# Block outputs stored by an indirect transfer that skips empty slots, with all y rows set once under the merge

## What was changed

Each block's output is now stored by an indirect transfer: slot p of block t goes to row 128 t + p if it holds a token, and to a row out of bounds, which is skipped, if it is empty. The row numbers are made on VectorE in the routing. In the loop of rounds the column of row numbers is copied to a fixed place first, since the block number is a register there. Rows that are not stored must still hold finite numbers, so all 136 blocks of `y_rows` are filled, by two transfers of 68 blocks each that ScalarE issues when attention is done, ahead of the merge; the earlier fill of blocks 80 to 135 is gone.

```diff
@@ -269,6 +269,7 @@
         rows = sb("rows", [P, (PARTS + RING) * ROUNDS], I32)
         ends = sb("ends", [P, 4], I32)
         idx = sb("idx", [P, 4], I32)
+        put = nc.alloc_sbuf_tensor_at("put", [P, MAXB + LOOP], I32, offset=at["wrt"])
         xg = sb("xg", [P, 2, D])
         xgT = sb("xgT", [P, 2, NC, P])
         moe_from = len(pool)
@@ -494,7 +495,7 @@
             nc.gpsimd.memset(xg[:], 0.0).then_inc(S("tile_set"), 1)
             pool_.wait_ge(S("tab_ready"), 1)
             pool_.wait_ge(S("tile_set"), 6)
-            pool_.wait_ge(S("y_tail_set"), 16)
+            pool_.wait_ge(S("y_set"), 32)
 
 
             def gather(t, b):
@@ -506,13 +507,11 @@
                 pool_.indirect_dma_start(xgs[b], None, hn_rows, bass.IndirectOffsetOnAxis(idx[:, b:b + 1], 0),
                                          bounds_check=T - 1, oob_is_err=False).then_inc(S(f"gathered{b}"), 16)
 
-            def store_y(t, b):
-
-                pool_.wait_ge(S("ya"), t + 1)
-                pool_.wait_ge(S("yd"), t + 1)
+            def store_y(t, b, row_of):
+
                 pool_.nop().then_inc(S("pool_turn"), 1)
-                pool_.dma_start(y_blocks[bass.ds(t, 1)].rearrange("a p d -> (a p) d"), yb[:, b, :])\
-                    .then_inc(S(f"stored{b}"), 16)
+                pool_.indirect_dma_start(y_rows, bass.IndirectOffsetOnAxis(row_of, 0), yb[:, b, :], None,
+                                         bounds_check=MAXB * P - 1, oob_is_err=False).then_inc(S(f"stored{b}"), 16)
 
             def gather_pairs(i):
 
@@ -525,7 +524,6 @@
                                              bounds_check=MAXB * P - 1, oob_is_err=False)\
                         .then_inc(S(f"ld_y{i % 2}" if n % TOPK < TOPK // 2 else f"gathered{2 + i % 2}"), 16)
 
-            y_blocks = y_rows.rearrange("(b p) d -> b p d", p=P)
             gather(0, 0)
             gather(1, 1)
             pool_.wait_ge(S("xd"), 1)
@@ -541,14 +539,20 @@
                     gather(t + AHEAD, (t + AHEAD) % 4)
                 elif t >= MAIN - 2:
                     gather(t + 4, t % 2)
-                store_y(t, t % 2)
+                pool_.wait_ge(S("ya"), t + 1)
+                pool_.wait_ge(S("yd"), t + 1)
+                store_y(t, t % 2, put[:, t:t + 1])
             pool_.wait_ge(S("ends_ready"), 1)
             rounds = pool_.value_load(ends[0:1, 0:1], min_val=1, max_val=ROUNDS)
             with pool_.Fori(0, rounds) as m:
                 for k in range(LOOP):
                     t = LOOP * m + (MAIN + k)
                     pool_.wait_ge(S("xt_ready"), t + 3)
-                    store_y(t, k)
+                    pool_.wait_ge(S("ya"), t + 1)
+                    pool_.wait_ge(S("yd"), t + 1)
+                    nc.gpsimd.tensor_copy(put[:, MAXB + k:MAXB + k + 1], put[:, bass.ds(t, 1)]).then_inc(S("put_taken"), 1)
+                    pool_.wait_ge(S("put_taken"), LOOP * m + (k + 1))
+                    store_y(t, k, put[:, MAXB + k:MAXB + k + 1])
                     gather(t + 4, k)
             steps = pool_.snap(LOOP * rounds + MAIN)
             for k in range(2):
@@ -588,9 +592,6 @@
                 act.wait_ge(S("u_ready"), k + 1)
                 f(ublk[:, :, k, :], psum[:, 2 + k % 2, 0:SSM].rearrange("p (g c) -> p g c", c=CH), ACT.Copy)\
                     .then_inc(S("u_taken"), 1)
-
-            act.dma_start(y_rows.rearrange("(b p) d -> p b d", p=P)[:, MAIN:MAXB, :], bcast(const[:, 0:D], 1, MAXB - MAIN))\
-                .then_inc(S("y_tail_set"), 16)
 
             for q in range(4):
                 act.wait_ge(S("Ut_ready"), q + 1)
@@ -690,6 +691,9 @@
 
 
             act.wait_ge(S("O_taken"), 2 * HEADS)
+            y_parts = y_rows.rearrange("(b p) d -> p b d", p=P)
+            for lo, hi in ((0, MAXB // 2), (MAXB // 2, MAXB)):
+                act.dma_start(y_parts[:, lo:hi, :], bcast(const[:, 0:D], 1, hi - lo)).then_inc(S("y_set"), 16)
 
             def weights_hi(f_):
                 act.wait_ge(S(f"ld_m{f_ % 2}"), 16 * (f_ // 2 + 1))
@@ -1466,6 +1470,11 @@
             own.wait()
             own.add(v.scalar_tensor_tensor(out=tab[:, 0:MAXB], in0=psum[:, 2, 0:MAXB], scalar=-1.0, in1=empty[:],
                                            op0=ALU.add, op1=ALU.add))
+            own.wait()
+            tsc(empty[:], empty[:], float(MAXB * P // SKIP + 1), ALU.mult, const[:, C_COL:C_COL + 1], ALU.add)
+            own.wait()
+            own.add(v.scalar_tensor_tensor(out=put[:, 0:MAXB], in0=iota[:], scalar=float(P), in1=empty[:],
+                                           op0=ALU.mult, op1=ALU.add))
             own.add(v.tensor_copy(pair_row[:], dst[:, 0].rearrange("p i k -> p (i k)")))
             own.add(v.tensor_copy(pair_gate[:], dst[:, 1].rearrange("p i k -> p (i k)")))
             own.wait()
```

## The computation

```python
def moe(xn, ...):
    ...
    _, top_idx = lax.top_k(masked, TOP_K)            # 8 of 64 experts for each token
    top_w = jnp.take_along_axis(scores, top_idx, axis=-1)
    top_w = top_w / jnp.sum(top_w, axis=-1, keepdims=True) * ROUTED_SCALE
    ...
    def expert_step(acc, ew):
        wg, wu, wd, g = ew
        hid = jax.nn.silu(xf @ wg) * (xf @ wu)
        return acc + (hid * g[:, None]) @ wd, None
    routed, _ = lax.scan(expert_step, jnp.zeros_like(xf), (...))
    ...
```

## Where the time went without the edit

| | |
|---|---|
| time, median of 3 (range) | 1674.32 us (1673.51 to 1677.72) |
| the profiled execution: its own time, span | 1685.19 us, 1683.5 us |
| TensorE busy, over the span | 1548.5 us (92%) |
| VectorE, ScalarE, GpSimd busy | 791.1, 442.5, 239.2 us |
| HBM read, written | 241.09 MB, 89.13 MB |
| the 82 block stores: first and last issued, one issue | 991.4 and 1510.2 us, 0.57 us |
| one indirect transfer on GpSimd: issue | 1.03 us |
| a cast on GpSimd and the wait for it | 0.2 us, 0.85 us |
| merge weights: issued, then used by ScalarE (third chunk) | 497.2 us, 514.3 us |

### One profiled run, no edit

One profiled execution on the slowest core, in us unless ns is written; L12 is line 12 of the kernel. 1 busy time (PEld: TensorE's weight loads), 2 busy tenths in 40 slices (PEclk: granted clock), 3 DMA queues, 4 the chain that ended last, 5 costly groups with the idle time before them and its releaser, 6 DMA issues.

```text
span 1683.5 us, 19966 instructions
## 1 busy us (share of the span) xinstructions
PE 1548.5 (92%) x7698; PEld 1047.4 (62%) x7698; DVE 791.1 (47%) x1312; ACT 442.5 (26%) x897; POOL 239.2 (14%) x337
## 2 busy tenths in 40 slices
PE   6999779999899999979988789999999999973997
PEld 5776554544467667668844356676677677643765
DVE  6649856667541211143277722322322322336895
ACT  4133443333331110132201012222222222222443
POOL 1000000000000000000000032222322232227540
PEclk9989889999999999999989899999999999996999
DMA  6593000000030010033260489999999999859881
GB/s 248 201 398 126 1 1 1 1 1 35 1 119 35 35 69 35 0 135 128 101 275 0 149 335 401 386 381 373 344 371 378 343 371 364 305 222 327 290 294 51
DMA packets 72031, 321.09 MB, mean 191 GB/s; under 512 B 12608, under 2 KB 14976, under 8 KB 61312
## 3 DMA queue, kind: packets, MB, share of 16 engines
q1 hardware_dynamic: 31344, 180.32, 28.3%
q0 software_dynamic: 33408, 110.13, 17.3%
q10 hardware_dynamic: 7184, 29.36, 4.4%
HBM read 241.09 MB, written 89.13 MB: 196 GB/s over the span
## 4 chain that ended last, share of the span: by engine, by line
PE 70%; DVE 14%; DMA 9%; issue 3%; SPq 2%; POOL 1%; ACT 1%; POOLq 0%; DVEq 0%; ACTq 0%
PE psum L1974 12%; PE psum L1992 7%; PE psum L1787 7%; DMA y_rows<-lp 6%; PE psum L1834 5%; PE psum L1850 3%; PE psum L1848 3%; PE psum L1849 3%; PE psum L1961 3%; PE psum L1810 2%; PE psum L1630 2%; PE psum L1811 2%; PE psum L1911 2%; PE psum L1873 2%; PE psum L2043 2%
## 5 line engine op out<-in xcount | busy, mean ns | idle before, releaser
L1974 PE MATMUL psum<-wexp,xgT 128*32 128x256 f32 (+1 forms) x2176 | 296.5, 386 | 6.9 <-DMA wexp<-in_w_exp 6.9
L1974 PEld LDWEIGHTS psum<-wexp,xgT 128*32 128x32 f32 (+1 forms) x2176 | 229.7, 149 | 85.5 <-issue 38.8
L568 ACT ACTIVATE lp<-psum 128x512 f32<-128x512 f32 (+1 forms) x164 | 70.1, 437 | 374.0 <-PE psum L1974 187.2
L1992 PE MATMUL psum<-wexp,lp 128*32 128x512 f32 (+1 forms) x544 | 156.8, 609 | 0.0
L1787 PE MATMUL psum<-pexp,vaug 128*128 128x512 f32 x256 | 132.7, 599 | 0.0
L876 DVE TENSOR_TENSOR sg<-sg,psum 128x512 f32<-128x512 f32 x32 | 20.6, 684 | 202.3 <-ACT sg L568 202.3
L1510 DVE COPY lp<-psum 128x512 f32<-128x512 f32 x82 | 56.5, 689 | 121.9 <-DMA y_rows<-lp 101.6
L568 ACT ACTIVATE pexp<-psum 128x512 f32<-128x512 f32 x128 | 76.4, 597 | 139.7 <-PE psum L1811 139.7
L1848 PE MATMUL psum<-xh,wh 128*128 128x512 f32 x256 | 106.0, 414 | 0.0
L1504 DVE COPY lp<-psum 128x128 f32<-128x128 f32 x82 | 24.0, 292 | 168.9 <-PE psum L1980 168.9
L1161 DVE TENSOR_REDUCE smax<-psum 128x1 f32<-128x1024 f32 x64 | 78.1, 1222 | 47.9 <-PE psum L1773 47.9
(11 more groups left out here) (295 smaller groups left out, 2553.1 us busy)
## 6 DMA issues: line engine op xcount, KB each, us to landing
wexp<-in_w_exp SPq DMA_DIRECT2D x72, 1536.0 KB, 9.8
y_rows<-lp POOLq DMA_DIRECT2D x82, 512.0 KB, 10.6
y_rows<-const ACTq DMA_DIRECT2D x1, 28672.0 KB, 78.1
wm<-in_w_merge SPq DMA_DIRECT2D x8, 1408.0 KB, 5.9
htile<-in_x SPq DMA_DIRECT2D x8, 512.0 KB, 3.7
h_rows<-htile SPq DMA_DIRECT2D x8, 512.0 KB, 2.6
hn_rows<-hntile SPq DMA_DIRECT2D x8, 512.0 KB, 2.6
wpg<-in_w_ple_gate SPq DMA_DIRECT2D x16, 256.0 KB, 11.7
```

What stands on the lines that cost most here:

```text
L568: return nc.scalar.activation(out_, in_, func, **kw)
L1974: ins = mm(psum[own_rows, 2 + b, 0:2 * F], xgT[:, b, c, own_rows], wexp[:, slot, 2 * F * c:2 * F * c + 2 * F], start=(c == 0), stop=(c == ...
L1992: ins = mm(psum[own_rows, 4 + 2 * b + nh, :], hidT[:, b, own_rows], wexp[:, slot, at:at + HALF], start=True, stop=True)
```

## Forecast, written ahead of the run

The prediction took TensorE to set the expert stage's pace, with the DMA engines nearly full beside it. It summed 1674.3 - 5 + 0.4 + 1.5 + 1 = 1672 us, with 1663 to 1682 us in 8 of 10 cases.

## Timing with the edit

The edit cost 4.8% of the run time.

The changed kernel takes 1755.68 us (median of 4 runs, 1755.07 to 1756.24) against 1676.02 us for the kernel before (4 runs): ratio 1.048, 95% interval 1.046 to 1.050. It is slower by 79.7 us; 1672 us was forecast. The profiled execution has a span of 1753.3 us. One execution of one experiment, that with the fill alone, took 4081.91 us and is left out of its ratio, and nothing is read from its trace.

What follows compares the result with a forecast made beforehand.

Steps and rivals of the forecast that it cites:

- The fill runs under the merge and adds 1 us: Merge: with the fill beside them, weight loads land in up to 14 us, not 5.9, within 12 to 17 available; 1 us added.
- The strongest way to slower: Merge: fill starves weight loads, or its second half holds ScalarE's queue until the first drains; about 1695 us; slower had 0.22.
- The whole fill takes 194 us and ends near 655 us: Under the merge: the fill of y grows from 28.7 to 71.3 MB, about 194 us, ending near 655 us, before the gathers.
- The store saves 5 us: Expert stage: about 9.4 of 43 MB no longer written, mostly beside a full TensorE; 5 us saved.
- the two terms for waits: Expert stage: 2 us saved by fewer store waits early on, 3 us by a shorter last weight load.
- The added work, about 2 us: Routing: two small VectorE operations, 0.4 us; last round: the cast, its wait and the longer issue, about 1.5 us.
- Taking the fill out of the first 140 us gives nothing back: Start of the kernel: removing the old fill from the first 140 us gives nothing measurable back.

## Looking back

### Why the kernel got slower, and where the prediction failed

The main cause is shown: the change issues its fill of `y_rows` as two transfers of 35.7 MB, one right after the other, from ScalarE. The first issue takes 0.44 us, the second 83.42 us, because it is held until the first transfer has nearly drained (it lands after 96.8 us). The split of the merge's first weights stands behind it in ScalarE's program, and TensorE's products wait for what is made from that split: TensorE stands idle for 77.2 us ahead of them, and the merge's first sigmoids come at 560.6 us. With the fill as one transfer of the same bytes at the same place they come at 480.2 us, and the kernel takes 1673.7 us, no different from the kernel before (ratio 0.9999, 0.9981 to 1.0017); against the 1755.7 us of the changed kernel that is 82.0 us for one issue of 83.4. With the fill alone put into the kernel before, it takes 1752.9 us. With half the fill issued by GpSimd it takes 1676.0 us, and with the second half issued by ScalarE some 130 us later, 1673.7 us. TensorE's granted clock fell to 0.50 while it stood still; since the loss is no longer than the hold, that left no cost of its own that shows.

Point by point:

- *The fill runs under the merge and adds 1 us.* This is the step that failed: the fill as issued cost some 80 us. The term counted the fill's bytes and what they do to the merge's weight loads, and took the issue as free. The bytes are nearly free: with the fill as one transfer the DMA engines moved 419 GB/s under a TensorE busy 50.00 of 50.00 us, and the weight loads went from 5.9 to 10.6 us to landing, within the 12 to 17 us that the prediction had read as their slack. The order in ScalarE's program was not free.
- *The strongest way to slower.* The prediction named this very wait, the second half holding ScalarE's queue until the first has drained, but lumped it with late weight loads at about 1695 us. The numbers to price it stood beside it: the old fill of 56 blocks landed in 78.1 us, which makes 95 us for the first 68 (96.8 measured). A hold of that length ahead of an instruction that TensorE waits for gives up to 1674 + 95 = 1769 us; the last 13 us were not held, and 1755.7 us were measured. A time far outside the range followed from the prediction's own numbers.
- *The whole fill takes 194 us and ends near 655 us.* A slip in units: the old fill's 28,672 KB are 29.4 MB, not 28.7, and at its rate 71.3 MB take 190 us. The second half landed 196.2 us after its issue, at 653.5 us, and the single transfer took 208.0 us: slower than the old rate, so the near hit is partly luck. Nothing in the forecast hangs on it.
- *The store saves 5 us.* It saves nothing that shows. The bytes did go, 9.4 MB less through GpSimd's queue (100.70 MB after, 110.13 before). But the 82 stores span 518.8 us before, from 991.4 to 1510.2, and 518.2 us after, from 1063.1 to 1581.3; with the old direct stores and only the fill moved (56 blocks in two transfers) they span 518.2 us too. The pace was TensorE's, 6.3 us a block, as the prediction said, and in that stretch TensorE stood still for 10.3 us before and for 10.3 us after. VectorE's idle time until a store had landed did shrink, from 101.6 to 86.9 us, but it was not the pace. So neither of the two terms for waits came: 2 us for the stores, and 3 us for the last weight load, which went from 9.29 to 9.03 us. The whole change with a fill that holds nobody, one transfer early, has the ratio 0.9998 (0.9983 to 1.0012).
- *The added work, about 2 us.* The longer issue is there (1.01 us against 0.57), and so is the cast in the last round. It lies below what these comparisons resolve, some 2 to 4 us.
- *Taking the fill out of the first 140 us gives nothing back.* Nothing that the total shows. The trace has a small change: beside the old fill each of SyncE's 15 small transfers took about 1.5 us to issue and some 8 us to land, without it 0.6 and 2 us, and the VectorE work that waits for them started 2.1 us sooner (126.82 against 128.93 us).

What stays open is what exactly is held until 13 us before the landing. Both sizes left the same 13 us, and in that stretch the DMA engines moved much the same: 406 GB/s from 541 to 553 us behind the larger first transfer, 421 GB/s from 493.5 to 506 us behind the smaller. That makes an estimate of up to 5.2 and 5.4 MB not yet written when ScalarE came free, which would fit a queue of a fixed depth behind the issuer; no run here looked into it. Nor was a small transfer tried behind a large one, or two large ones in a row from SyncE or GpSimd.

### What to carry to other kernels

An issue of a transfer is an instruction in its engine's program: if a large transfer from the same engine is still in flight, the next issue can be held for most of that transfer's time (83.4 of 96.8 us here, on ScalarE), and everything behind it in the program with it. Issue such a fill as one transfer, from an engine with nothing urgent behind it, or space the parts by more than a part's own time; before calling a background transfer free, price it once by its bytes and once by what stands behind its issue. And bytes taken from DMA engines that were 96% full bought nothing here, since the chain next to them ran through TensorE.

### What the runs showed of the hardware

- A second large transfer on ScalarE's queue holds ScalarE until about 13 us before the first lands: 83.4 us behind 35.7 MB (96.8 us to landing), 33.3 us behind 14.7 MB (46.6 us). A single transfer of 71.3 MB is issued in 0.44 us, and a second of 35.7 MB in 0.42 us when the first has landed. With the second half issued by GpSimd nobody is held.
- The Trainium skill's page "DMA: Bandwidth & Descriptors", section "Issuing engines are not separate DMA queues", states that transfers of ScalarE, SyncE and GpSimd run on the same 16 DMA engines and interleave, and that a second issuing engine saves only the sequencer's time for the start, "which is usually small relative to the DMA itself". The first half agrees: from two issuers the halves landed together, after 202.9 and 206.2 us, and a single transfer after 208.0. On the second half the measurement decides: here the start took 83.4 us of a transfer that landed after 196.2, and a second issuer saved all of it.
- GpSimd took 3.1 us to issue 35.7 MB, ScalarE 0.44 us. It did not matter, since GpSimd had nothing else to do there.
- A fill at 420 GB/s beside the merge nearly doubled the time to landing of 1.4 MB loads from another queue (5.9 to 10.6 us), and did not slow TensorE.
